# Another order of z and x pieces in the weight stream of a hybrid decoder layer

**Profile.** The page is one execution under the profiler, slowest core; times in us unless marked ns, Lnnn a source line. Parts: engine busy times, 40 slices in busy tenths (PEclk is TensorE's granted clock), DMA queues, the critical chain, the costliest instruction groups (busy, mean ns, idle before and its releaser), DMA issues.

```text
span 787.0 us, 7952 instructions; the slowest of 8 cores (773.2 to 787.0 us)
## 1 busy us (share of the span) xinstructions
PE 653.3 (83%) x3304; PEld 322.4 (41%) x3304; DVE 284.2 (36%) x374; ACT 202.2 (26%) x313; POOL 41.6 (5%) x84
## 2 busy tenths in 40 slices
PE   2899999999999999999989867777776666667756
PEld 1456665887777877633233322222221111111111
DVE  4688796978885674386120000000000000000001
ACT  4686654444443653311110100000000000000000
POOL 1102000100111000011100000000000000000000
PEclk9978888999999999999979999999999999999999
DMA  8999999898889999999999999999999999999995
GB/s 249 331 311 320 309 334 328 279 329 289 268 268 319 314 307 308 292 332 308 333 332 345 344 343 332 343 344 340 351 333 343 344 343 336 350 339 341 345 334 173
DMA packets 37871, 251.50 MB, mean 320 GB/s; under 512 B 4644, under 2 KB 4972, under 8 KB 8332
## 3 DMA queue, kind: packets, MB, share of 16 engines
q1 hardware_dynamic: 36168, 246.11, 93.4%
q0 software_dynamic: 1568, 4.73, 2.0%
q10 hardware_dynamic: 100, 0.16, 0.1%
HBM read 248.15 MB, written 3.01 MB: 319 GB/s over the span
## 4 chain that ended last, share of the span: by engine, by line
PE 48%; DMA 45%; DVE 4%; ACT 1%; issue 1%; SPq 0%; DVEq 0%; ACTq 0%
DMA raw<-in_w_stream 42%; PE ps L1348 10%; PE ps L1305 5%; PE ps L1306 5%; PE ps L1307 5%; PE ps L1361 5%; PE ps L1228 4%; PE ps L1229 4%; PE ps L1230 4%; DMA hst<-in_st_ssm 2%; DMA x_res<-in_x_all 1%; DVE wlo L803 1%; PE ps L1394 1%; ACT whi L555 1%; PE ps L1469 0%
## 5 line engine op out<-in xcount | busy, mean ns | idle before, releaser
L1361 PE MATMUL ps<-raw,hid 128*40 128x512 f32 x512 | 129.9, 627 | 64.1 <-DMA raw<-in_w_stream 64.0
L1348 PE MATMUL ps<-raw,xn 128*64 128x512 f32 x512 | 125.1, 620 | 38.7 <-DMA raw<-in_w_stream 37.8
L803 DVE TENSOR_TENSOR wlo<-raw,whi 128x2048 fp32r<-128x2048 f32 x51 | 116.1, 2286 | 38.7 <-ACT whi L555 38.5
L555 ACT ACTIVATE whi<-raw 128x2048 fp32r<-128x2048 f32 x51 | 97.0, 1909 | 26.4 <-DMA raw<-in_w_stream 17.5
L1361 PEld LDWEIGHTS ps<-raw,hid 128*40 128x40 f32 x512 | 29.2, 120 | 164.0 <-DMA raw<-in_w_stream 91.0
L1305 PE MATMUL ps<-xhi,whi 128*128 128x264 f32 x320 | 93.2, 291 | 1.6 <-DVE wlo L803 1.6
L1306 PE MATMUL ps<-xlo,whi 128*128 128x264 f32 x320 | 91.2, 285 | 0.0
L1307 PE MATMUL ps<-xhi,wlo 128*128 128x264 f32 x320 | 91.1, 285 | 0.0
L1348 PEld LDWEIGHTS ps<-raw,xn 128*64 128x64 f32 x512 | 34.8, 140 | 116.4 <-issue 56.6
L1141 DVE TENSOR_TENSOR tmp<-ps,post 104x512 f32<-104x512 f32 x4 | 2.8, 692 | 200.2 <-ACT squares L748 200.2
L1183 DVE TENSOR_TENSOR hid<-hrelu 128x160 f32<-128x160 f32 x16 | 5.2, 326 | 185.6 <-ACT hrelu L777 185.6
(11 more groups left out here) (240 smaller groups left out, 579.1 us busy)
## 6 DMA issues: line engine op xcount, KB each, us to landing
raw<-in_w_stream SPq DMA_DIRECT2D x228, 1024.0 KB, 30.7
raw<-in_w_stream SPq DMA_DIRECT2D x16, 256.0 KB, 11.3
xt<-in_x_all SPq DMA_DIRECT2D x1, 1024.0 KB, 16.8
hst<-in_st_ssm POOLq DMA_DIRECT2D x4, 256.0 KB, 13.3
hs_out<-hs_new POOLq DMA_DIRECT2D x4, 256.0 KB, 9.3
hp_out<-hp_new POOLq DMA_DIRECT2D x4, 256.0 KB, 10.6
xt<-in_x_all SPq DMA_DIRECT2D x1, 768.0 KB, 6.9
x_res<-in_x_all SPq DMA_DIRECT2D x1, 320.0 KB
```

What stands on the lines that cost most here:

```text
L555: act.activation(whi[HI_SLOT[i]][:], raw[s][:], ACT.Copy).then_inc(hi_done, 1)
L803: dve.tensor_tensor(wlo[s][:], raw[s][:], whi[HI_SLOT[i]][:].bitcast(F32), ALU.subtract).then_inc(low_done, 1)
L1348: last = pe.matmul(ps[at:at + TILE, bank, :], stands[:, k, :], w[:, n * BLK:(n + 1) * BLK], start=k < 2, stop=k >= KT - 2)
L1361: last = pe.matmul(ps[at:at + MINE, bank(n), :], stands[:, k, :], w[:, n * BLK:(n + 1) * BLK], start=first, stop=final)
```

**Timings so far.**

| | us |
|---|---|
| runs (3) | 786.48, 781.99, 786.33; median 786.33 |
| profiled execution, own time | 789.32 |
| its span on the slowest core | 787.0 |
| PE / VectorE / ScalarE busy | 653.3 / 284.2 / 202.2 |
| chain that ended last | PE 48%, DMA 45% of the span |

**Task.**

```python
def mixer(u, ...):
    proj = u @ w_in                      # columns [z | xBC | dt | glu]
    xbc_c = silu(causal_depthwise_conv(xbc, 4 taps))      # x, B, C
    y = ssd_scan(x, dt, A, B, C, h0) + d_skip * x
    ssd_out = group_rmsnorm(y * silu(z)) * ssd_norm_w
    v = glu[:, :D_CONV] * sigmoid(glu[:, D_CONV:])
    conf_out = silu(layernorm(causal_depthwise_conv(v, 31 taps)))
    return concat([ssd_out, conf_out]) @ w_out
x = x + rmsnorm(mixer(rmsnorm(x)))
x = x + rmsnorm(square(relu(rmsnorm(x) @ w_up)) @ w_down)
```

**Change tried.** Turns 0 to 26 of the 48 are put in another order; from turn 27 on each turn is what it was. The number of pieces of each kind and the steps tied to piece numbers stay as they are.

```diff
-TURNS = 5 * "XZZXZ" + "XZ" + 4 * "XCC" + "X" + 8 * "C"
+TURNS = 8 * "XZZ" + 3 * "X" + 4 * "XCC" + "X" + 8 * "C"
 X_PIECES = [Q_XZ + n for n, turn in enumerate(TURNS) if turn == "X"]
 Z_PIECES = [Q_XZ + n for n, turn in enumerate(TURNS) if turn == "Z"]
```

**Estimate beforehand.** The prediction took TensorE to bound the kernel from first to last x piece. Two waits, 3.3 and 2.3 us, together 5.6 us, gave 791.9 us; with a third regained it forecast 790.0 us, between 784 and 796.

**After the run.** The kernel now needs 0.64% more time.

| | before | after |
|---|---|---|
| median of 10 runs, us | 785.54 | 790.88 |
| ratio after to before, 95% interval | | 1.0064 (1.0041 to 1.0086) |
| span of the profiled execution, us | 787.0 | 788.5 |
| median span, cores 0 to 3 / 4 to 7, us | 775.0 / 781.7 | 780.0 / 784.3 |
| PE busy on the slowest core, us | 653.3 | 647.7 |

The account below looks back on a forecast made before the run.

Parts of the forecast that it names:

- TensorE bounds this stretch, and a new order can't make it faster: First to last x piece: TensorE busy 20.00 of 20 us in both windows shown, so the order has nothing to gain.
- TensorE waits for the low half at position 21: Position 21: the x piece's low half queues behind VectorE's centering at 20, so TensorE waits about 3.3 us.
- TensorE waits at position 26 for the bank of the first of four x pieces: Positions 24 to 27: ScalarE empties the first piece's bank only after the fourth's high half; 2.3 us of waiting.
- A third of the waits is regained: After the waits: transfers go on and the earlier z-rich stretch lets them run ahead, regaining a third of 5.6 us.
- The rival that the forecast named: After position 27: slots not full, stream ahead by a piece or two cancels both waits; 785 us, no chance of its own.

**Why the prediction was right or wrong.**

The kernel became slower by 0.64% (0.41 to 0.86%), about 5.0 us of 785.54, because TensorE, which sets the pace between the first and the last x piece, now waits twice for a step that kept its position while the x pieces moved. The main cause is the first wait: VectorE does the LayerNorm centering at position 20 ahead of the low half of the x piece that now stands at 21, and TensorE's program waits for that low half before it starts on the piece. With only the centering moved one position on, the loss was gone within the measurement (ratio to before 1.0009, 0.9989 to 1.0028); with both waits taken away the new order took 779.74 us beside 779.82 of the kernel before (1.0001, 0.9986 to 1.0016); and the old order with the same wait put in lost 0.49% (1.0049, 1.0030 to 1.0068).

- *TensorE bounds this stretch, and a new order can't make it faster.* Right. With no wait in the way, TensorE's program from the C folds at position 1 to the cumulated dt at position 34, two steps that stand where they stood, took 120.3 us in the old order, on the six cores that kept the full clock, and 120.3 or 120.4 in the new one.
- *TensorE waits for the low half at position 21.* Right in kind, by the trace and by the kernels that moved the centering. The size was 2.69 us instead of the forecast 3.3: TensorE had not only a z piece to do meanwhile but also the two matmuls that fold a z block, which the sum left out.
- *TensorE waits at position 26 for the bank of the first of four x pieces, because ScalarE's copy stands behind the high half of the fourth.* Right in kind; 1.51 us instead of 2.3. Here too the fold of a z block (1.05 us) fell into the wait. Taken away alone, it left the kernel at 1.0046 of before, so it is the smaller part.
- *A third of the waits is regained, because transfers go on in them and the z-rich stretch lets them run ahead.* Wrong. This is the step that failed, though both of its reasons held. The transfers went on in the first wait (share 1.00, 326 GB/s in 240 to 245 us on the slowest core), and on core 0 the stream ran ahead earlier, by about 1.2 MB (321 against 308 GB/s in 140 to 230 us). But the stream gave the lead back in the four x pieces, where the next transfer has to wait until TensorE has used a piece (267 against 317 GB/s in 230 to 290 us, with a share of 0.12 in 265 to 270). By 330 us core 0 had moved 1.4 MB less than in the kernel before, an estimated 4 us at the 336 GB/s that it moved from 330 to 440 us. How much came back can be read from the average over all cores and runs: with only the copy moved, with only the centering moved, and in the old order with the wait put in, the cores ended 3.6, 1.1 and 4.0 us later than in the kernel before, 8.7 us in all, against 4.0, 1.6 and 4.4 us, 10.0 in all, that TensorE lost between the two fixed steps in their profiled executions. By these averages about an eighth came back, and not a third; each average has a standard error of 0.2 to 0.3 us.
- *What was not in the sum*: on some cores the granted clock fell behind the first wait, which costs about 1.4 us more there (below).

The forecast of 790.0 us, 3.7 us above the 786.33 that it started from, came near to the measured 5.0 us partly by luck, because errors went against each other: the waits were put at 5.6 us and were 4.2; a third of them was to come back and little did; and the clock's share was not foreseen. The rival that the forecast named, a stream ahead by a piece or two that cancels the waits, did not come about: the lead of about a piece was there at 230 us, and it was gone after the four x pieces.

What stays open: the time from the conformer folds to the end differs by a few us between cores of one execution (403.0 to 409.4 us in the kernel with only the centering moved), so a loss or gain of about one us there can't be followed on single cores. Whether a tenth or two of the waits comes back, or none, is not settled.

**What to carry to other kernels.**

When a stream of pieces is put in another order, list the steps that are tied to a position and do not move, and look at each engine's program for what now stands ahead of the operand that the pacing engine needs next. An engine that runs its program in order makes an urgent step wait for one that is itself waiting, even where the two share no data; in this kernel moving one step by one position took back the loss. A lead of the transfers repays a wait only if it lasts until the transfers become the limit; here it was gone before that, in a stretch in which TensorE took longer over each piece.

**What the runs showed of the hardware.**

After the first wait TensorE's granted clock fell on some cores and not on others, in the same program. With only the copy moved (the wait of 2.7 us at position 21 kept), core 6 shows in its windows:

```profile
234.00:238.00 4.00, 1.59 (x7) 1.59 (x8) 3.76 (x5) 0.14 (x1) 0.11 (x1) 0.78 1.03 332
238.00:242.00 4.00, 4.00 (x29) 4.00 (x29) 1.30 (x1) 2.67 (x4) 0.08 (x1) 0.80 1.05 346
```

and core 4, with the same wait:

```profile
234.00:238.00 4.00, 1.55 (x12) 1.55 (x13) 3.80 (x5) 0.10 (x1) 0.07 (x1) 1.00 1.02 334
238.00:242.00 4.00, 4.00 (x36) 4.00 (x35) 1.26 (x1) 2.71 (x4) 0.12 (x1) 1.00 0.99 332
```

On core 6 the first x matmuls after the wait start 0.22 us apart, until about 239.5 us, and 0.12 us after that, which fits the two levels of 1.2 and 2.4 GHz; on core 4 the clock stays at 1.00. From the C folds to the cumulated dt core 4 took 123.2 us and core 6 124.6 us, against 120.3 without a wait, so the lower clock cost some 1.4 us on top of 2.9 us (123.2 - 120.3) for the wait. In that kernel six of eight cores show the lower clock (0.79 or so in 234 to 242 us); with both waits taken away, all eight took 120.3 or 120.4 us. The Trainium skill ("TensorE: Matmul & The Clock Gate", section "What's actually happening") describes the low clock as the default that activity lifts; that the fall came right behind a stretch in which TensorE did nothing agrees with it. In this kernel a wait of 2.9 us thus cost half as much again on those cores. A wait is not the only thing that a lower clock comes with: in the kernel before, core 7 shows 0.88 in 270 to 275 us with TensorE busy throughout. What lowered it there, and why two cores kept the full clock behind the wait, stays open.
